# Gate projections of the second merge moved into attention heads 6 and 7, and two psum banks in the attention prologue

**Profile.** How to read it: one execution, slowest core, us unless ns; L and a number is a source line. 1 busy time by engine, 2 the same in 40 slices (tenths; PEclk the granted TensorE clock), 3 DMA queues, 4 the chain that set the end, 5 groups by cost and what they waited for, 6 DMA issues and landing times.

```text
span 3360.7 us, 25348 instructions
## 1 busy us (share of the span) xinstructions
PE 2921.7 (87%) x8611; PEld 1469.9 (44%) x8611; DVE 1142.2 (34%) x2228; ACT 561.5 (17%) x1144; POOL 214.5 (6%) x205
## 2 busy tenths in 40 slices
PE   7755998879999999989996699999883999999994
PEld 4322444434444444555554444444443444444442
DVE  4897412453341001455555510131442111111113
ACT  1100002103341001433333300001310000000000
POOL 3233000120000000000000000000002000000001
PEclk9877999899999999999997799999895999999997
DMA  4000200112130000100001041121044699999987
GB/s 126 26 0 0 107 0 25 51 63 56 29 103 25 19 22 19 38 20 20 19 0 51 1 156 50 63 75 63 0 163 145 218 333 331 335 344 334 333 326 288
DMA packets 182590, 367.70 MB, mean 109 GB/s; under 512 B 10500, under 2 KB 55936, under 8 KB 182496
## 3 DMA queue, kind: packets, MB, share of 16 engines
q1 hardware_dynamic: 166960, 315.54, 26.8%
q0 software_dynamic: 10928, 34.21, 2.9%
q10 hardware_dynamic: 4608, 16.78, 1.2%
HBM read 320.86 MB, written 45.65 MB: 109 GB/s over the span
## 4 chain that ended last, share of the span: by engine, by line
PE 64%; DVE 16%; issue 8%; DVEq 4%; ACT 3%; POOL 2%; DMA 2%; POOLq 1%; SPq 0%; ACTq 0%
PE psum L179 60%; DVEq L1612 4%; DVE ho_mx L1613 3%; ACT e L1456 2%; DVE wmix L1613 1%; DVE rot L1613 1%; DVE wmix L1997 1%; DVE wcos L1613 1%; PE psum L941 1%; PE psum L1252 1%; POOLq L644 1%; DVE qkv L1613 1%; POOL xr L645 1%; DVE gr L1613 1%; DVE qkv L1968 0%
## 5 line engine op out<-in xcount | busy, mean ns | idle before, releaser
L179 PE MATMUL psum<-regA,ring 128*128 128x512 f32 x1536 | 668.4, 595 | 10.7 <-issue 5.1
L179 PE MATMUL psum<-ring,regA 128*128 128x384 f32 (+1 forms) x1280 | 460.1, 515 | 16.8 <-ACT qkv L1415 15.1
L179 PEld LDWEIGHTS psum<-regA,ring 128*128 128x128 f32 x1536 | 291.8, 191 | 380.8 <-issue 380.8
L179 PE MATMUL psum<-slots,xgT 128*128 128x512 f32 x1024 | 448.5, 596 | 1.4 <-DVE xgT L2194 1.4
L179 PEld LDWEIGHTS psum<-ring,regA 128*128 128x128 f32 x1280 | 241.5, 193 | 211.4 <-issue 69.4
L179 PEld LDWEIGHTS psum<-slots,xgT 128*128 128x128 f32 x1024 | 193.4, 191 | 233.7 <-issue 231.8
L179 PE MATMUL psum<-slots,aT 128*128 128x512 f32 x512 | 225.1, 592 | 0.9 <-DVE aT L2208 0.9
L179 PE MATMUL psum<-regB,ring 128*128 128x512 f32 x512 | 222.3, 592 | 0.0
L2194 DVE TENSOR_TENSOR xgT<-psum,cols 128x1024 f32<-128x1024 f32 x32 | 39.2, 1225 | 471.1 <-PE psum L1252 417.2
L179 PEld LDWEIGHTS psum<-regB,ring 128*128 128x128 f32 x512 | 97.3, 190 | 122.5 <-issue 122.5
L179 PEld LDWEIGHTS psum<-slots,aT 128*128 128x128 f32 x512 | 94.9, 190 | 108.7 <-issue 108.7
(11 more groups left out here) (469 smaller groups left out, 2664.8 us busy)
## 6 DMA issues: line engine op xcount, KB each, us to landing
slots<-in_w_gate_up_dram SPq DMA_DIRECT2D x64, 2048.0 KB, 14.9
slots<-in_w_down_dram SPq DMA_DIRECT2D x32, 2048.0 KB, 9.9
ring<-in_w_in_dram SPq DMA_DIRECT2D x40, 512.0 KB, 6.0
ring<-in_w_in_dram SPq DMA_DIRECT2D x9, 2048.0 KB
y_scratch<-ys ACTq DMA_DIRECT2D x32, 512.0 KB, 8.5
x_scratch<-xr SPq DMA_DIRECT2D x24, 512.0 KB, 2.6
ring<-in_w_out_dram SPq DMA_DIRECT2D x4, 2048.0 KB
xr<-x_scratch SPq DMA_DIRECT2D x16, 512.0 KB, 4.0
```

What stands on the lines that cost most here:

```text
L179: last = nc.tensor.matmul(o, l, r, start=(n == 0), stop=(n == len(terms) - 1))
```

**Old kernel.**

| what | value |
|---|---|
| measured time, median of 3 | 3360.11 us |
| span of the profiled execution | 3360.7 us |
| TensorE matmul busy | 2921.7 us (87%) |
| VectorE, ScalarE busy | 1142.2 us (34%), 561.5 us (17%) |
| prologue, first projection's start to the last one's end | 1240.8 to 1344.9 us |
| a head with projections (from one turn of the outputs, L1030, to the next: 1583.7 to 1658.3) | 74.6 us |
| head 7's last values (L179 on `vv`), start and duration | 1931.13 us, 3.79 us |
| merge: two pieces of 256 matmuls of TensorE without a wait | 110.83 and 110.12 us |
| last product of the merge ends | 2163.5 us |
| score products of a block's 1024 keys (L1006), eight matmuls | 1.99 us |

**Reference program.**

```python
proj = h @ w_in
lru_in, lru_gate, q, k, v, g_lru, g_attn = jnp.split(proj, splits, axis=-1)
...
o_attn = diff_attention(q, k, v, cos, sin, q_norm, k_norm, lam, lambda_init, subln)
y_attn = o_attn @ w_attn_o
mixed = sigmoid(g_lru) * y_lru + sigmoid(g_attn) * y_attn
x = x + mixed @ w_out
# diff_attention, per head: w = softmax(q0 k0) - lam * softmax(q1 k1); o = rms_norm(w @ v)
# causal in blocks of 128 queries: block j sees keys of blocks 0 to j
```

**Modification.** Gate chunks 0 to 5 are made in halves, twelve in all, in query blocks 0 to 5 of heads 6 and 7, into `pair[2]`. ScalarE takes the tanh of each half into a buffer kept for it (`mth` has eight now). Gate chunk 6 is made before the turn of head 7's outputs, chunk 7 after it. The merge then has only the eight output projections, over all four psum pairs. The weights of the gates come into slots 0 and 1 during heads 5 and 6. In the prologue the projections alternate between `pair[2]` and `pair[3]`. The score products go column half by column half with the two maps inside, the memory rows are loaded later, and their turn comes after the first block of the next product.

```diff
-        mth = [at(f"mth{n}", [P, SEQ], S0 + 4096 * n) for n in range(2)]
-        mtmp = at("mtmp", [P, SEQ], S0 + 8192)
+        mth = [at(f"mth{n}", [P, SEQ], S0 + 4096 * n) for n in range(KT)]
+        mtmp = at("mtmp", [P, SEQ], S0 + 36864)
...
+        EARLY = 6
+        merge_pair = [pair[(2, 3, 1, 0)[m % 4]] for m in range(KT)]
...
+            sp.wait_ge(S("head_free"), 48 * HEADS)
+            slot_load(sp, 0, w2, GATE_A)
             sp.wait_ge(S("head_free"), 48 * HEADS + 48)
-            slot_load(sp, 0, I["w_attn_o_2"][0], 0)
-            slot_load(sp, 1, w2, GATE_A)
+            slot_load(sp, 1, w2, GATE_A + HALF)
+            sp.wait_ge(S("wt_turned"), 8 * HEADS)
+            slot_load(sp, 2, I["w_attn_o_2"][0], 0)
             sp.wait_ge(once("heads_done"), nth("heads_done", 1))
-            slot_load(sp, 2, I["w_attn_o_2"][0], HALF)
-            slot_load(sp, 3, w2, GATE_A + HALF)
+            slot_load(sp, 3, I["w_attn_o_2"][0], HALF)
+            slot_load(sp, 0, I["w_out_2"][0], 0)
+            slot_load(sp, 1, I["w_out_2"][0], HALF)
+            sp.wait_ge(S("merged"), KT + 5)
             for t in range(2):
                 sp.dma_start(mrow[t], ...)
-            slot_load(sp, 0, I["w_out_2"][0], 0)
-            slot_load(sp, 1, I["w_out_2"][0], HALF)
...
# TensorE
-            def project(h, t, par):
+            def project(h, t, par, o=None):
...
-                pe.wait_ge(S("qkv_taken"), h * 8 + t + 1)
-                products(pair[2][:, 0:384],
+                if o is None:
+                    o = pair[2]
+                    pe.wait_ge(S("qkv_taken"), h * 8 + t + 1)
+                elif h * 8 + t:
+                    pe.wait_ge(S("qkv_taken"), h * 8 + t)
+                products(o[:, 0:384],
...
+            def gate_terms(m, c):
+                return [(ring[:, m // 4, k, (m % 4) * P:(m % 4 + 1) * P], regA[:, k, c * HALF:(c + 1) * HALF])
+                        for k in range(KT)]
+
+            def early_gate(n):
+                if n in (0, 8):
+                    slot_ready(pe, n // 8)
+                pe.wait_ge(S("qkv_taken"), 8 * HEADS + 1 + n)
+                products(pair[2][:, 0:HALF], gate_terms(n // 2, n % 2)).then_inc(S("gate_made"), 1)
+                if n == 7:
+                    slot_done(pe, 0)
...
-                for m in range(2):
-                    for c in range(0, n, HALF):
+                for c in range(0, n, HALF):
+                    for m in range(2):
...
-            def attend(h, par, first=False, norms=True, projects=True):
+            def attend(h, par, first=False, norms=True, gates=None):
...
                         project(h + 2, j, par)
+                    elif j < EARLY:
+                        if j > 4 and norms:
+                            pe.wait_ge(S("qkt_taken"), (h + 1) * 4 + j - 4)
+                        early_gate(gates + j)
...
-                    project(h, t, h)
+                    project(h, t, h, pair[2 + t % 2])
...
-            attend(HEADS - 2, 0, projects=False)
-            attend(HEADS - 1, 1, norms=False, projects=False)
+            attend(HEADS - 2, 0, gates=0)
+            attend(HEADS - 1, 1, norms=False, gates=EARLY)
+            pe.wait_ge(S("exp_done"), 8 * HEADS + 1)
+            for c in range(2):
+                last = products(pair[1][:, c * HALF:(c + 1) * HALF], gate_terms(6, c))
+            last.then_inc(S("merge_g"), 1)
             turn_o(HEADS - 1)
-            merge(KT, ((0, 1), (2, 3)), ...)
-            (turn of the two memory rows)
+            for c in range(2):
+                last = products(pair[0][:, c * HALF:(c + 1) * HALF], gate_terms(7, c))
+            last.then_inc(S("merge_g"), 1)
+            slot_done(pe, 1)
+            for m in range(KT):
...
+                for c in range(2):
+                    last = products(merge_pair[m][:, c * HALF:(c + 1) * HALF],
+                                    [(ring[:, 2 + m // 4, k, (m % 4) * P:(m % 4 + 1) * P],
+                                      regB[:, k, c * HALF:(c + 1) * HALF]) for k in range(KT)])
+                last.then_inc(S("merge_y"), 1)
...
                     last.then_inc(S("o_rows_ready"), 1)
+                    if t == 0:
+                        turn_mem_rows()
# ScalarE
+            def early_gate(n):
+                act.wait_ge(S("gate_made"), n + 1)
+                nc.scalar.activation(mth[n // 2][:, (n % 2) * HALF:(n % 2 + 1) * HALF], pair[2][:, 0:HALF], ACT.Tanh,
+                                     scale=0.5).then_inc(S("qkv_taken"), 1)
...
-                    if projects:
+                    if gates is None:
                         project(h + 2, j, par)
+                    elif j < EARLY:
+                        early_gate(gates + j)
# VectorE, after head 7: the combination of the eight chunks, then the norm of the memory rows
```

More of the change, by code:

```diff
@@ L1046, in attend @@
                     if j >= 4 and norms:
-                        turn_qk(h + 1, 1 - par, j - 4, (h + 2) * 8 + j + 1 if projects else 8 * HEADS)
+                        turn_qk(h + 1, 1 - par, j - 4,
+                                (h + 2) * 8 + j + 1 if gates is None else 8 * HEADS + min(j + 1, EARLY))
                 turn_weights(h, NT - 1)
@@ L1061, in _ @@
             attend(HEADS - 3, 1)
-            attend(HEADS - 2, 0, projects=False)
-            attend(HEADS - 1, 1, norms=False, projects=False)
-            turn_o(HEADS - 1)
[L1065 to L1073, removed]
+            attend(HEADS - 2, 0, gates=0)
@@ new lines, in _ @@
+            for m in range(KT):
+                if m % 4 == 0:
+                    slot_ready(pe, 2 + m // 4)
+                if m == 0:
+                    pe.wait_ge(S("ot_taken"), HEADS + 1)
+                    pe.wait_ge(S("o_taken"), 8 * HEADS + 1)
+                    pe.wait_ge(S("qkv_taken"), 8 * HEADS + 1 + 2 * EARLY)
+                elif m in (2, 3):
+                    pe.wait_ge(S("merge_t"), KT + m - 1)
+                elif m >= 4:
+                    pe.wait_ge(S("merged"), KT + m - 3)
+                for c in range(2):
[3 more added lines that the diff above has]
+                last.then_inc(S("merge_y"), 1)
+                if m % 4 == 3:
+                    slot_done(pe, 2 + m // 4)
@@ L1075, in _, with turn_mem_rows @@
+            def turn_mem_rows():
+                for t in range(2):
+                    pe.wait_ge(S("mrow_normed"), t + 1)
+                    for k in range(KT):
+                        last = nc.tensor.transpose(pair[2 + t][:, k * P:(k + 1) * P], mrow[t][:, k * P:(k + 1) * P], ident)
+                    last.then_inc(S("m2_turned"), 1)
             slot_ready(pe, 0)
@@ L1400, in _, with merge_gates @@
                     nc.scalar.activation(sq, sq, ACT.Sqrt, scale=-1.0).then_inc(S("root_ready"), 1)
-            def merge_gates(count0):
+            def merge_gates():
                 for m in range(KT):
-                    act.wait_ge(S("merge_g"), count0 + m + 1)
+                    act.wait_ge(S("merge_g"), m + 1)
                     if m >= 2:
-                        act.wait_ge(S("merged"), count0 + m - 1)
+                        act.wait_ge(S("merged"), m - 1)
                     nc.scalar.activation(mth[m % 2], pair[2 * (m % 2) + 1], ACT.Tanh, scale=0.5
@@ L1410, in _, with project @@
             act.wait_ge(S("lru_done"), KT + 1)
-            merge_gates(0)
-            def project(h, t, par):
+            merge_gates()
+            def project(h, t, par, o=None):
                 act.wait_ge(S("qkv_ready"), h * 8 + t + 1)
-                nc.scalar.copy(qkv[par][:, t], pair[2][:, 0:384]).then_inc(S("qkv_taken"), 1)
+                nc.scalar.copy(qkv[par][:, t], (pair[2] if o is None else o)[:, 0:384]).then_inc(S("qkv_taken"), 1)
+            def early_gate(n):
+                act.wait_ge(S("gate_made"), n + 1)
+                nc.scalar.activation(mth[n // 2][:, (n % 2) * HALF:(n % 2 + 1) * HALF], pair[2][:, 0:HALF], ACT.Tanh,
+                                     scale=0.5).then_inc(S("qkv_taken"), 1)
             def squares(h, par):
@@ L1446, in take_values, with attend @@
                                      ).then_inc(S("o_taken"), 1)
-            def attend(h, par, norms=True, projects=True):
+            def attend(h, par, norms=True, gates=None):
                 for j in range(NT):
@@ L1486, in _ @@
             attend(HEADS - 3, 1)
-            attend(HEADS - 2, 0, projects=False)
-            attend(HEADS - 1, 1, norms=False, projects=False)
+            attend(HEADS - 2, 0, gates=0)
+            attend(HEADS - 1, 1, norms=False, gates=EARLY)
+            for m in range(EARLY, KT):
+                act.wait_ge(S("merge_g"), KT + m - EARLY + 1)
+                nc.scalar.activation(mth[m], pair[(1, 0)[m - EARLY]], ACT.Tanh, scale=0.5).then_inc(S("merge_t"), 1)
             for t in range(2):
@@ L1493, in _ @@
             act.sem_inc(once("mrow_squared"), 1)
-            merge_gates(KT)
             for t in range(NT):
@@ L2033, in _ @@
```

(8 more changed lines are left out.)

**Outcome.** The kernel now needs 2.4% less time.

The changed kernel takes 3278.82 us (median of 4 runs, 3277.11 to 3280.66) against 3359.78 us: a ratio of 0.9756, 95% interval 0.9742 to 0.977, so 81 us less. The profiled execution has a span of 3278.9 us.

The account below looks back on a forecast made before the run. TensorE's own work was taken to bound the kernel in all three places, with gaps left by ScalarE and VectorE. Terms -19 - 90 + 15 + 6 = -88 us gave 3272 us, range 3262 to 3287.

Parts of the forecast that it names:

- The prologue: Sixteen projections before the heads: two psum banks let the second fill idle time, fourteen follow at 5.16 us; saves about 19 us.
- From head 7's last values to the merge's end: Stretch of 228.6 us falls to 138.5: four half chunks, the turn, eight output chunks; saves 90 us.
- What heads 6 and 7 give back: Both heads grow by the gates set into them: head 6 by +6 us, head 7 by +15 us.
- the subtraction of the projections: Head 6: a usual head of 74.6 us, gates 1.7 us longer than projections, less projections of blocks 6 and 7: about 77.5.
- The tail: End of head 7, behind block 6: 2.7 us come back from the full clock.
- What was counted as nothing: New order of the score products and later turn of the memory rows: no effect on the time.
- The sum: Whole kernel: -19 - 90 + 15 + 6 = -88 us, giving 3272 us.
- The way to slower: Output chunks: TensorE drops to the lower clock, their 110 us double, about 3382 us; chance of slower 0.02.

**Why the prediction was right, and where it missed.**

Forecast were 3272 us, in a range of 3262 to 3287; measured 3278.8. The main cause of the 81 us is the place of the twelve half gates: 82 us of products that stood in a closed run of TensorE went into two heads whose blocks wait for VectorE and ScalarE. With those gates alone put back behind head 7, everything else as changed, the kernel took 3335.7 us, 57 us more. The second cause is the second psum bank in the prologue: with it alone taken away the kernel took 3299.4 us, 20.6 us more.

**The prologue (forecast -19 us): right.** It went from 104.1 to 85.1 us. The reasoning was that each projection waited for ScalarE's copy out of the one bank (period 6.00 us, arithmetic 5.16) and that the second projection would fall into 7.0 us of idle time. Both were seen to come back on one bank.

**From head 7's last values to the merge's end (forecast -90 us): right, 1.8 us too much.** The forecast counted four half chunks of gates, the turn of head 7's outputs and eight output chunks, 138.5 us; the stretch took 140.3. The term that was too small is the first gate chunk: it took 14.96 us as recorded, where 13.7 were set. TensorE came to it from head 7's last values at a granted clock of 0.50; where it came at the full clock, with the half gates of blocks 4 and 5 moved to blocks 6 and 7, the same chunk took 13.90 us. The rest is two short interruptions of 0.36 and 0.26 us.

**What heads 6 and 7 give back (forecast +6 and +15 us): right in kind, 4 us short.** Measured were +8.4 and +16.3 us.

The step that missed in head 6 is the subtraction of the projections that a usual head has in blocks 6 and 7. The forecast was a usual head of 74.6 us, plus 1.7 us for each gate, less those two projections. Its terms don't give the 77.5 us that it names: 74.6 + 6 x 1.7 - 2 x 5.16 is 74.5. (The 74.6 us are right for the head between the turns at 1508.41 and 1583.05. The head that the table of the kernel before names for them, from 1583 to 1658 us, took 75.3, and heads with projections took 74.6 to 76.1 us.) The table cuts a head at the first score products of block 6 and of the next head:

| from turn to turn | to block 6, us | blocks 6 and 7, us | to the next turn, us |
|---|---|---|---|
| before, head 2, eight projections (starts 1508.41, 1550.81, 1574.79, 1583.05) | 42.4 | 24.0 | 8.3 |
| before, head 6, none (1809.41, 1848.72, 1872.59, 1880.77) | 39.3 | 23.9 | 8.2 |
| changed, head 6, gates in blocks 0 to 5 (1790.67, 1838.90, 1861.90, 1870.41) | 48.2 | 23.0 | 8.5 |
| gates of blocks 4 and 5 moved to 6 and 7, head 6 (1792.03, 1830.87, 1858.27, 1866.45) | 38.8 | 27.4 | 8.2 |

Taking two projections, 10.3 us of products, out of blocks 6 and 7 shortened them by 1.0 us: TensorE then waited for VectorE's weights and ScalarE's copies, and its clock fell.

In head 7 the forecast put block 6 at 50 us instead of 33 after the turn, and 2.7 us back at the tail from the full clock. The end of block 6's score products moved from 32.3 to 49.5 us, as forecast. The tail is the step that missed: from there to the end of the last values it took 21.8 us before and 20.9 after, 0.9 us back and not 2.7, since the clock was low again at the last values (3.79 us both times). The forecast also read head 7 of the kernel before as half idle at a clock near 0.72. TensorE was busy there for 38.7 of 59.3 us, at a granted clock of 0.67; the window with 0.72 reached 13 us into the merge.

Behind the gates, in block 7 of both heads, the granted clock falls: its mean is 0.76 over the last 21 us of head 6 and 0.89 over the 31 us around head 7's end. The half gate behind head 6's last values took 7.94 us instead of 7.13. With the gates of blocks 4 and 5 moved to blocks 6 and 7, the last values took 2.05 us, head 6 fell by 5.3 and head 7 by 2.5 us, and the kernel took 3273.2 us. In head 6 the 14 us of gates taken out of blocks 4 and 5 shortened the head by 9.4 us up to block 6, and put into blocks 6 and 7 they cost 4.4. These differences hold both effects, the clock kept and gates set where VectorE sets the pace; how they divide wasn't measured.

The Trainium skill, "TensorE: Matmul & The Clock Gate", part 1, section "What's actually happening", says that "the default state is throttled, and activity releases the throttle". The rows agree: the same sixteen matmuls on `vv` took 3.79 us behind blocks without gates and 2.05 us behind blocks with them.

**What was counted as nothing (the new order of the score products, the later turn of the memory rows): right.** With the old order of the score products the kernel took 3277.4 us, and the eight matmuls of block 7 took 1.99 us in either order. The turn of the memory rows was not put back alone; it shows in no larger term, as all that follows the merge took 1197.3 us before and 1197.7 after.

**The sum.** Forecast -88 us, measured -81. The heads account for 4 us of that and the merge for 2. In the profiled pair another 2.3 us come from the stretch ahead of the first projection, which the change doesn't touch, and 2.0 us go the other way between the prologue and head 6.

**The way to slower (TensorE at 1.2 GHz during the output chunks, 3382 us): didn't happen.** Their two pieces of 128 matmuls took 55.17 us each, the full clock.

**What to carry to other kernels.**

When a closed run of products stands behind a stage that waits on other engines, move products into that stage, and count what the stage will grow by block for block. A block that TensorE binds grows by most of the product, a block bound by another engine by much less: two half gates of 7.03 us each cost 9.4 us in blocks 4 and 5 of head 6 and 4.4 us in blocks 6 and 7, what they did to the clock included. The same holds for taking products out: two projections fewer in blocks 6 and 7 saved 1.0 us. Look also at what the clock does in blocks that get nothing: behind the gates it fell, and head 7's last values took 3.79 us instead of 2.05. Where one psum bank sits between TensorE and a copying engine, TensorE waits for the copy with every product (a period of 6.00 us here, where 5.16 would do). A second bank took that away, and also let one more product run ahead into an idle start.

**What the runs showed of the hardware that was not expected.**

- TensorE can fall to the low clock without a long wait. In the changed kernel's head 6 no wait in blocks 6 and 7 is over 1.92 us, and the waits ahead of the fall, which comes near 1850 us, are 1.06 us at most. Yet the products on `vv` at 1858.19 took 3.78 us where 2.05 is usual.
- The clock can differ between two kernels in a stretch whose instructions are alike. Head 7 without gates took 54.2 us to the end of its last values in the kernel before and 51.1 us in the kernel with the gates behind it. In both the clock was at 1.0 about 20 us after the turn; in the kernel before it then fell twice more, to 0.54 and 0.50 over the score products of blocks 5 and 6 (2.75 and 3.37 us, against 1.56 and 1.77). Each is one profiled execution.
- The stretch ahead of the first projection, which no edit touches, took 1240.8 to 1244.4 us in six profiled executions (before 1240.8, changed 1243.0, one bank 1244.4, gates behind head 7 1243.7, old order 1242.1, gates in blocks 6 and 7 1244.4). Terms of 2 us can't be told in the total of a single profile, and have to be read between two instructions.
- Score products of 64 rows are quick: eight matmul instructions over 512 columns take 1.99 us, 0.25 us each, where one of 128 rows takes 0.43 (6.88 / 16). Whether the two maps alternate or follow each other changes nothing (1.99 us both ways). No experiment here shows why.
